# Encoder block on eight cores: the opening of the first feed-forward stage reordered (tiles of x, separate waits for gate and up weights, unit order, copies on the vector engine)

### Which function is being tuned?

```
x <- x + 1/2 * SwiGLU_1(RMSNorm(x))      # the stage that the change touches
h  = RMSNorm(x); x <- x + W_out(sum_i g_i * y_i)   # three token mixers
x <- x + 1/2 * SwiGLU_2(RMSNorm(x))
final RMSNorm

def rmsnorm(x, g):
    y = x * rsqrt(mean(x * x, axis=-1) + 1e-6)
    return y * g
def swiglu(x, w_gate, w_up, w_down):
    return (silu(x @ w_gate) * (x @ w_up)) @ w_down
# per core: x is 2048 x 1024, w_gate and w_up 1024 x 2816, w_down 2816 x 1024
```

### What was edited?

The 12 tiles of blocks 0 to 2 are loaded one by one with a semaphore each. The first 56 columns of the parameters go behind tile 0, the rest behind block 3. Block 1 is issued when the gate half of pair 1 has landed, block 2 when that of pair 2 has, block 3 when tile 9 has. POOL holds pair 2 back until tile 5 has landed, and the down weights until tile 9 has. Gate and up weights raise separate semaphores, and PE waits for the up half only ahead of the up matmuls. Units of the first group run in the order `FIRST_UNITS`: chunks 0 to 3 for block 0, chunks 0 to 3 for block 1, chunks 4 and 5 for both, then blocks 2 and 3 as before. Blocks 0 and 1 are normed in one piece each (`act_norm_landing`, `dve_norm_landing`), block 1 behind unit 3: ACT does square, Ln and Exp tile by tile and the scaled copy of the last tile, DVE the copies of the other three. A one-element Square stands ahead of ACT's first wait for x. The second feed-forward stage gets the separate waits too.

```diff
-        def act_norm_first(e):
+        def act_norm_landing(e, t0):
+            for t in range(t0, t0 + 4):
                 e.wait_ge(sm[f"xa{t}"], 16)
                 square(e, 1, t)
-                if t:
-                    scaled(e, 1, t - 1, t)
                 inverse_root(e, 1, t, 1, t + 1)
-            scaled(e, 1, 3, 4)
+            e.wait_ge(sm["n1_hb"], t0 + 3)
+            scaled(e, 1, t0 + 3, t0 + 4)
+        def dve_norm_landing(e, t0):
+            def copy(t):
+                if t >= 2:
+                    e.wait_ge(sm["n1_tr"], t - 1)
+                e.tensor_scalar(out=hbs[t % 2], in0=xs[:, t, :], scalar1=rstd[:, t:t + 1], scalar2=None, op0=ALU.mult
+                                )._wait_ge(sm["n1_rstd"], t + 1).then_inc(sm["n1_hb"], 1)
+            copy(t0)
+            copy(t0 + 1)
+            dve_norm_tile(e, 1, t0, 0)
+            copy(t0 + 2)
+            for t in range(t0 + 1, t0 + 4):
+                dve_norm_tile(e, 1, t, 0)
...
+        FIRST_UNITS = ([(cl, n) for n in range(2) for cl in range(4)] + [(cl, n) for n in range(2) for cl in (4, 5)]
+                       + [(cl, n) for n in (2, 3) for cl in range(6)])
...
-            e.dma_start(out=wgs[s][sl], ...).then_inc(sm[f"f{s}_w{sl}"], 16)
-            e.dma_start(out=wus[s][sl], ...).then_inc(sm[f"f{s}_w{sl}"], 16)
+            e.dma_start(out=wgs[s][sl], ...).then_inc(sm[f"f{s}_wg{sl}"], 16)
+            e.dma_start(out=wus[s][sl], ...).then_inc(sm[f"f{s}_wu{sl}"], 16)
...
+                    if s == 1 and pi == 2:
+                        e.wait_ge(sm["xa5"], 16)
                     pool_ffn_pair(e, s, wg_d, wu_d, pi)
+                if s == 1 and gi == 0:
+                    e.wait_ge(sm["xa9"], 16)
                 pool_ffn_down(e, s, wd_d, gi)
...
+                    if n == 0 and cc == 0:
+                        e.wait_ge(sm[f"f{s}_wu{sl}"], 16 * (pi // 3 + 1))
...
+                    if s == 1 and u == 3:
+                        for t in range(4, 8):
+                            pe_norm_tile(e, 1, t)
...
+            e.activation(out=stat[:, 63:64], in_=epsb[:, 0:1], func=AF.Square).then_inc(sm["setup"], 1)
+            act_norm_landing(e, 0)
...
-            e.dma_start(out=par[:], in_=par_d[:, :]).then_inc(sm["par"], 16)
-            for t in range(4):
+            for t in range(12):
+                if t in (4, 8):
+                    e.wait_ge(sm[f"f1_wg{t // 4}"], 16)
                 e.dma_start(out=xs[:, t, :], in_=x_d[128 * t:128 * t + 128, :]).then_inc(sm[f"xa{t}"], 16)
-            for i in range(1, 4):
-                e.wait_ge(sm[f"f1_w{i - 1}"], 32)
-                e.dma_start(out=xs[:, 4 * i:4 * i + 4, :], ...).then_inc(sm[f"x{i}"], 16)
+                if t == 0:
+                    e.dma_start(out=par[:, 0:56], in_=par_d[:, 0:56]).then_inc(sm["par"], 16)
+            e.wait_ge(sm["xa9"], 16)
+            e.dma_start(out=xs[:, 12:16, :], ...).then_inc(sm["x3"], 16)
+            e.dma_start(out=par[:, 56:NPAR], in_=par_d[:, 56:NPAR]).then_inc(sm["par"], 16)
```

More of the change, by code:

```diff
@@ L304, in act_norm_tile, with act_norm_beside @@
                 inverse_root(e, s, t - 1, 2, t // 2 + 1)
-        def act_norm_first(e):
-            for t in range(4):
+        def act_norm_landing(e, t0):
+            for t in range(t0, t0 + 4):
                 e.wait_ge(sm[f"xa{t}"], 16)
                 square(e, 1, t)
-                if t:
-                    scaled(e, 1, t - 1, t)
                 inverse_root(e, 1, t, 1, t + 1)
-            scaled(e, 1, 3, 4)
[L315 to L328, removed]
+            e.wait_ge(sm["n1_hb"], t0 + 3)
[12 more added lines that the diff above has]
+                dve_norm_tile(e, 1, t, 0)
+        def act_norm_beside(e, n, step):
+            t0 = 4 * n
+            if step == 1:
+                for t in (t0, t0 + 1):
+                    e.wait_ge(sm["x3" if n == 3 else f"xa{t}"], 16)
+                    square(e, 1, t)
+            if step == 2:
+                for t in (t0 + 2, t0 + 3):
+                    if n == 2:
+                        e.wait_ge(sm[f"xa{t}"], 16)
+                    square(e, 1, t)
+                inverse_root(e, 1, t0, 4, 7 + n)
+            if step in (3, 4):
+                scaled(e, 1, t0 + 2 * (step - 3), 7 + n)
+                scaled(e, 1, t0 + 2 * (step - 3) + 1, 7 + n)
         def pe_norm_tile(e, s, t):
@@ L354, in ffn_units, with first_done @@
             return [(cl, n) for cl in range(ncg) for n in range(4)]
+        def first_done(s, n):
+            return max(i for i, u in enumerate(ffn_units(s, 0)) if u[1] == n) + 1
         def units_before(gi):
@@ L389, in pe_ffn @@
                 ncg, c0, u0 = 2 * len(grp), 2 * grp[0], units_before(gi)
-                for i, (cl, n) in enumerate(ffn_units(gi)):
+                for i, (cl, n) in enumerate(ffn_units(s, gi)):
                     u = u0 + i
@@ L457, in dve_ffn @@
                 ncg = 2 * len(GROUPS[gi])
-                for i, (cl, n) in enumerate(ffn_units(gi)):
+                for i, (cl, n) in enumerate(ffn_units(s, gi)):
                     u = units_before(gi) + i
-                    if s == 1 and gi == 0 and n < 3 and cl == 5:
-                        for t in range(4 * n + 4, 4 * n + 8):
+                    if s == 1 and u in (11, 17):
+                        for t in range(8 if u == 11 else 12, 12 if u == 11 else 16):
                             dve_norm_tile(e, 1, t, 0)
@@ L465, in dve_ffn @@
                                     op=ALU.mult)._wait_ge(sm[f"f{s}_up"], u + 1).then_inc(sm[f"f{s}_glu"], 1)
+                    if s == 1 and u == 3:
+                        dve_norm_landing(e, 4)
                     if s == 1 and gi == 3:
@@ L504, in dve_mem_norm @@
             if i == 0:
+                e.wait_ge(sm["par"], 32)
                 e.tensor_tensor(out=lamp[:, 0:64], in0=par[:, 56:120], in1=par[:, 120:184], op=ALU.mult
@@ L1355, in dve @@
             e.wait_ge(sm["par"], 16)
-            for t in range(4):
-                dve_norm_tile(e, 1, t, 0)
+            dve_norm_landing(e, 0)
             dve_ffn(e, 1)
```

43 lines of the change are left out of this document (23 added, 20 removed).

### What does the profiler show before the change?

How to read it: one execution, slowest core, us unless ns; L and a number is a source line. 1 busy time by engine, 2 the same in 40 slices (tenths; PEclk the granted TensorE clock), 3 DMA queues, 4 the chain that set the end, 5 groups by cost and what they waited for, 6 DMA issues and landing times.

```text
span 1880.2 us, 28861 instructions; the slowest of 8 cores (1875.3 to 1880.2 us)
## 1 busy us (share of the span) xinstructions
PE 1787.5 (95%) x11712; PEld 920.5 (49%) x11712; DVE 789.4 (42%) x1314; ACT 722.1 (38%) x996; POOL 137.0 (7%) x165
## 2 busy tenths in 40 slices
PE   4999999999999999978999999989999999999997
PEld 2444444444554455533566666664454444344443
DVE  1334342422743256643544544445562242424228
ACT  5430111021842356631377777772362101010115
POOL 1010000000011100051000000002100100000000
PEclk9999999999999999998999999999999999999999
DMA  9351324413052434074010201006802522334004
GB/s 207 101 70 21 40 40 45 56 23 35 12 52 26 47 33 50 2 63 40 4 16 5 18 2 18 2 1 70 94 2 44 63 27 32 47 46 56 1 1 179
DMA packets 128479, 79.48 MB, mean 42 GB/s; under 512 B 68768, under 2 KB 116160, under 8 KB 128352
## 3 DMA queue, kind: packets, MB, share of 16 engines
q0 software_dynamic: 123328, 59.06, 28.5%
q1 hardware_dynamic: 5024, 18.58, 2.9%
HBM read 128.28 MB, written 8.39 MB: 73 GB/s over the span
## 4 chain that ended last, share of the span: by engine, by line
PE 88%; DVE 3%; ACT 3%; DMA 3%; POOL 1%; issue 1%; DVEq 0%; ACTq 0%; POOLq 0%
PE P L432 16%; PE B L404 15%; PE P L700 8%; PE P L413 8%; PE B L413 8%; PE B L1108 6%; PE B L711 4%; PE P L1092 4%; PE B L849 3%; DMA R<-ffn_w_up 2%; PE P L1306 2%; PE B L845 2%; PE B L585 1%; PE B L1043 1%; PE B L1052 1%; PE B L882 1%
## 5 line engine op out<-in xcount | busy, mean ns | idle before, releaser
L445 ACT ACTIVATE R<-B 128x512 f32<-128x512 f32 x176 | 105.1, 597 | 698.1 <-PE B L404 698.0
L404 PE MATMUL B<-hT,R 128*128 128x512 bf16 x1408 | 337.6, 383 | 11.1 <-DMA R<-ffn_w_up 9.0
L432 PE MATMUL P<-R 128*128 128x512 bf16 x1408 | 313.0, 379 | 1.0 <-DVE xs L478 0.3
L1183 ACT ACTIVATE R<-P 128x1024 bf16<-128x1024 f32 x256 | 255.1, 1024 | 88.4 <-PE P L1092 45.6
L404 PEld LDWEIGHTS B<-hT,R 128*128 128x128 bf16 x1408 | 137.9, 99 | 179.2 <-issue 18.6
L478 DVE SCALAR_TENSOR_TENSOR xs<-P,xs 128x512 f32<-128x512 f32 x256 | 177.0, 692 | 112.7 <-PE P L432 112.1
L432 PEld LDWEIGHTS P<-R 128*128 128x128 bf16 x1408 | 132.1, 97 | 175.5 <-issue 28.9
L700 PE MATMUL P<-hT,R 128*128 128x512 bf16 x768 | 183.2, 383 | 15.8 <-DMA R<-w_gate 15.8
L1108 PE MATMUL B<-R 128*128 128x129 bf16 x2048 | 162.9, 220 | 10.4 <-DVE R L1218 8.2
L413 PE MATMUL B<-hT,R 128*128 128x512 bf16 x704 | 168.6, 383 | 0.0
L464 DVE TENSOR_TENSOR R<-B,R 128x512 bf16<-128x512 f32 x88 | 60.9, 692 | 255.4 <-PE B L413 248.1
(11 more groups left out here) (157 smaller groups left out, 1677.3 us busy)
## 6 DMA issues: line engine op xcount, KB each, us to landing
R<-ffn_w_gate POOLq DMA_DIRECT2D x22, 512.0 KB, 9.4
R<-ffn_w_up POOLq DMA_DIRECT2D x22, 512.0 KB, 12.4
R<-ffn_w_down POOLq DMA_DIRECT2D x6, 1536.0 KB, 20.2
y<-R SPq DMA_DIRECT2D x16, 512.0 KB, 2.7
R<-w_in POOLq DMA_DIRECT2D x28, 256.0 KB, 8.9
xs<-x SPq DMA_DIRECT2D x3, 2048.0 KB, 15.9
R<-w_gate POOLq DMA_DIRECT2D x24, 256.0 KB, 5.8
R<-nab POOLq DMA_DIRECT2D x4, 768.0 KB, 8.9
```

Source lines behind the costliest of these rows:

```text
L404: ins = e.matmul(pg, lhsT=wgs[s][sl][:, k, cc * 128:(cc + 1) * 128], rhs=hT[:, k, n * 512:(n + 1) * 512], start=(k == 0), stop=(k == KD - 1))
L432: ins = e.matmul(bk(4 + d % 2), lhsT=actT[:, c, t * 128:(t + 1) * 128], rhs=wds[gi % 2][:, c, j * 512:(j + 1) * 512], start=(c == 0), stop ...
L445: e.activation(out=sgs[u % 2], in_=bk(u % 2), func=AF.Silu)._wait_ge(sm[f"f{s}_gate"], u + 1).then_inc(sm[f"f{s}_silu"], 1)
L1183: e.activation(out=dE[U % 3], in_=pairs[U % 2][:, :], func=AF.Exp, bias=-SLOPES[blk // 4] * 512.0 * abs(kt // 4 - blk % 4))._wait_ge(sm["d ...
```

### How long did it take before?

| | us |
|---|---|
| median of 3 runs (lowest, highest) | 1883.55 (1883.38, 2066.9) |
| the profiled execution | 1881.83 |
| its span on the slowest core, core 0 | 1880.2 |
| spans of the eight cores | 1875.3 to 1880.2 |
| PE busy on core 0 | 1787.5 (95%) |
| DVE, ACT, POOL busy on core 0 | 789.4, 722.1, 137.0 |
| mean granted TensorE clock, core 0 | 0.990 |

### What did the forecast say?

PE, at 95%, was taken to lose time in the opening waiting for w_up. Core 6's 124.4 plus the fixed 1751.7 gave span 1876.1, gain 4.1; 1883.55 - 4.1 = 1879.4, forecast range 1877.5 to 1881.5 (0.62).

### Did it help?

| | before | changed |
|---|---|---|
| median of all 9 runs each (lowest) | 1885.66 (1883.38) | 1878.75 (1877.97) |
| profiled execution | 1881.83 | 1877.97 |
| spans of the eight cores | 1875.3 to 1880.2 | 1872.9 to 1876.4 |
| first down matmul starts, core 0 / core 6 | 128.37 / 128.26 | 124.60 / 125.49 |

The medians differ by 6.9 because four of the nine runs of the kernel before (2054.13 to 2201.76) fell into a slower state, with a lower clock on one or both dies, which a kernel meets now and then and the ratios leave out; the other five have a median of 1883.65, 4.9 above the changed kernel. The predicted time was 1879.4; of its steps, one was mis-sized and one that I had taken as fixed is not.

What follows compares the result with a forecast made beforehand.

Steps and rivals of the forecast that it cites:

- What bounds the kernel and what the load order brings: Opening: w_up waits cost PE time; with x issued later, pair 1's up half lands at 27 to 29, without a wait.
- 28 to 30 by turns with x's packets: Pair 1's up half: if DMA engines alternate between queues, its last packets take 3 us and land near 28 to 30.
- rivals of a late or starved up half: Pair 1's up half: late at 30 to 33, 1880 to 1883, chance 0.14; starved at 37.3, 1885.7, chance 0.05.
- DVE's copies do not hold POOL: Rival at 7 to 13 us: DVE's copies delay POOL's descriptors, up half at 31.2, 1881.5; chance 0.04.
- The stall that comes instead: Between units 3 and 4: block 1's norm on ACT leaves PE 10.8 us without a unit; unit 4 at 45.0.
- the rest of the group: Unit 4 to first down matmul: 69.2 for 20 units, 5.8 for two norms, 2.5 for the restart; end at 122.5.
- The first start: Unit 0 starts 1.8 plus 3.72 after tile 3 lands at 12.4: 17.9 on core 0, 19.8 on core 6.
- 0.7 of freed transfer: Start: 192 KB of parameters leaving the queue's front brings tile 3 in 0.7 us earlier, lower bound 0.
- The rest as fixed: Everything behind the opening, from 128.54 on core 0, stays at 1751.7 us.
- 124.4: End of the first group on core 6, the slowest core, giving a span of 1876.1, a gain of 4.1.
- the distance of the median from the profiled execution: Profiled execution taken to lie 1.7 under the median of the runs: 1877.7 against 1879.4.
- The separate waits: Gate and up waits: neither bites at unit 0; in the second stage separate waits are worth nothing.

Runs made afterwards that it cites:

- e3: Changed kernel with the loads started in the old order and pair 2 not held back: 1885.85, ratio 1.0009 to the kernel before.
- e8: Changed kernel with the three scaled copies of blocks 0 and 1 back on ACT: 1883.87, ratio 0.9991 to the kernel before.
- e1: Changed kernel with ACT's and DVE's norm of block 1 behind unit 2 instead of unit 3: 1874.31, ratio 0.9953 to the kernel before.
- e0: The changed kernel once more, unedited, as the mark for variants: 1877.80, ratio 0.9984 to the kernel before.
- e4: Changed kernel with PE waiting for gate and up weights together ahead of the gate half: 1878.40.
- e7: Changed kernel with POOL issuing weight pair 0 only when tile 0 of x has landed: 1876.51.
- e10: Changed kernel with the edits of e6 and e7 together: 1874.28, ratio 0.9943 to the kernel before.
- e9: Changed kernel with first-group units in the old order, six chunks of a block before the next: 1877.83, ratio 0.9963 to the kernel before.
- e11: Changed kernel with the old unit order and the norm of block 1 behind unit 1: 1874.00, ratio 0.9950 to the kernel before.
- e2: Changed kernel with ACT's and DVE's norm of block 1 behind unit 1 instead of unit 3: 1873.25, ratio 0.9946 to the kernel before.
- e6: e2 with PE's transposes of tiles 4 and 5 moved behind unit 3's gate half: 1872.41.

### Why was the prediction right, and where it was not?

**What bounds the kernel and what the load order brings: right.** The wait for w_up is gone from page and chain, the up half of pair 1 landed at 26.6 to 27.6, at the low end of the 27 to 29 forecast, and was not waited for. The 28 to 30 by turns with x's packets did not come: it landed only 2.5 to 3.4 us after block 1 was issued, when it was all but through. e3 shows that the gain needs this. The rivals of a late or starved up half fall with it, and DVE's copies do not hold POOL here: pair 1 was 4.5 us ahead of its need on core 6 with the copies running, and in e8, without them, its up half landed at 26.4 to 27.4 (mean 26.9) where it did at 26.6 to 27.6 (mean 27.0) with them.

**The stall that comes instead: right in place, cause and size.** 10.8 us were forecast between units 3 and 4, with no square waiting for x; core 6 shows 10.9, and e1 gives back one unit's time for one unit's shift. Then the rest of the group: from unit 4 to the first down matmul 69.2 + 5.8 + 2.5 = 77.5 was forecast; core 6 has 125.49 - 48.1 = 77.4.

**The first start: the step that failed.** "Tile 3 then lands at 12.4 ... and unit 0 3.72 later: 17.9" on core 0, and 19.8 on core 6. The 1.8 + 3.72 behind the landing hold (15.11 to 20.70 is 5.6), and ACT is no longer the limit (e8: its copies cost 1.4 at the start). The landing is what was mis-sized. On core 0 it came at 14.91, 2.5 later than forecast, on core 6 at 15.11, 0.8 later. I had taken one core's landing and moved it by 0.7 of freed transfer. But tile 3 landed at 13.1 to 15.1 over the eight cores before (mean 14.05) and at 13.1 to 15.1 after (mean 13.79); over six profiles with this start (the changed kernel, e0 to e4) the mean is 13.5. So the mean moved by 0.3 to 0.5, which the scatter of such means hardly allows to tell from nothing, the latest core, which sets the time, by nothing, and the core that is latest changes: core 0 had been the luckiest. e7 shows what the tail mostly hangs on: with the weights held back, no core lies above 13.1; in e10, with the same hold, one lies at 13.7 and the others at 12.9 or below.

**The rest as fixed: half right.** 1751.7 was core 0's value, from the end of its last unit's matmuls at 128.54 (the first down matmul starts at 128.37, which makes it 1751.8); core 6 of the changed kernel took 1876.4 - 125.49 = 1750.9. This 0.8 pays back most of the 1.1 by which core 6 was later than 124.4, so the span came to 1876.4 where 1876.1 was forecast, with two misses of about a microsecond that cancel, which is luck. Core 6 had 1751.4 before the change (1879.7 - 128.26), so part of this miss is that I took core 0's value for it. The same holds for the distance of the median from the profiled execution, 0.8 and not 1.7: 1877.97 became 1878.75, not 1879.4.

**What I costed at nothing.** The separate waits are worth nothing on the latest core (e4) and 0.6 to 1.5 us on six others (2.0 to 2.9 us idle there for 1.41). The unit order I took as given; e9 and e11 show that it brings nothing, and in the opening costs 2.1 us with the norm late and 0.6 with it early. The copies on DVE I had priced at the start only; e8 shows that with the norm in one piece they carry 2.7 us more at unit 4.

### What carries over to other kernels?

When a transfer is taken off the path, write down what the instruction order puts there next: here a norm in one piece behind unit 3 took 10.8 us of PE, and moving that piece forward by a unit or two (e2, e6: 1873.25 and 1872.41) was worth about as much again as the whole change. Price a start by the latest of all cores and not by one core's landing, and a load order by which queue's packets run beside the wanted ones. And where a shorter opening does not arrive at the end, compare the granted clock stretch by stretch before blaming the edit.

### What did the runs show of the hardware?

- **The restart has no fixed price.** Behind a gap of some 11 us unit 4 starts with 8 matmuls at 3.57 us on most cores; behind gaps of 3.5 to 5.4 us, with transposes in them, it starts at 1.89 on five of eight cores of e6 and three of eight of e10. Light work with small gaps (790 to 800 us) can drop the clock as well: 1.00 in one kernel, 0.82 in another, same instructions, and both in two runs of the same kernel.
- **Landings scatter by 2 us.** The fourth 512 KB tile, issued at 2.91 on every core, landed between 12.4 and 15.6 with weights beside it, and between 11.7 and 13.7 with the weights held back (e7, e10).
